# All four first u tiles of the pooling computed in attention's last slots

**Trace summary.** The page is one execution under the profiler, slowest core; times in us unless marked ns, Lnnn a source line. Parts: engine busy times, 40 slices in busy tenths (PEclk is TensorE's granted clock), DMA queues, the critical chain, the costliest instruction groups (busy, mean ns, idle before and its releaser), DMA issues. The chain is left out here.

```text
span 2283.0 us, 34443 instructions
## 1 busy us (share of the span) xinstructions
PE 2196.0 (96%) x13054; PEld 1113.6 (49%) x13054; DVE 1420.3 (62%) x2310; ACT 1138.3 (50%) x2165; POOL 1006.1 (44%) x749
## 2 busy tenths in 40 slices
PE   8999999999899899999999999899899997999998
PEld 4555555554344445545545555444465543444443
DVE  6999999987554444544544544667558884345322
ACT  7766666576773433534434534333358875334111
POOL 2988888887888102111121121266248886000000
PEclk9999999999999999999999999999999999999999
DMA  5011111033334310100100010265536654102222
GB/s 216 29 47 47 32 40 43 29 119 119 108 128 166 80 38 6 56 1 5 56 1 6 1 37 20 97 162 143 153 71 123 118 101 81 36 16 102 83 102 93
DMA packets 182172, 166.15 MB, mean 73 GB/s; under 512 B 133295, under 2 KB 153391, under 8 KB 180984
## 3 DMA queue, kind: packets, MB, share of 16 engines
q1 hardware_dynamic: 182008, 163.94, 25.6%
HBM read 96.65 MB, written 35.80 MB: 58 GB/s over the span
## 5 line engine op out<-in xcount | busy, mean ns | idle before, releaser
L1178 DVE SCALAR_TENSOR_TENSOR cv_tap_sum<-cv_glu,cv_prm,cv_tap_sum 128x1024 f32<-128x1024 f32 x326 | 418.8, 1288 | 11.9 <-ACT cv_tap_sum L666 2.4
L931 POOL TENSOR_TENSOR mixed<-mixed,cv_tap_products 128x1024 f32<-128x1024 f32 x153 | 363.9, 2378 | 77.7 <-ACT cv_tap_products L681 62.2
L100 PE MATMUL cv_proj<-H_hi,cv_w_ga 128*128 128x416 f16 (+1 forms) x640 | 216.8, 339 | 8.2 <-DVE H_lo L1151 8.2
L101 PE MATMUL cv_proj<-H_lo,cv_w_ga 128*128 128x416 f16 (+1 forms) x640 | 216.8, 339 | 0.0
L102 PE MATMUL cv_proj<-H_hi,cv_w_ga 128*128 128x416 f16 (+1 forms) x640 | 216.7, 339 | 0.0
L1900 POOL TENSOR_TENSOR gm_q_inter<-gm_q_rel,gm_block_decays 128x512 f32<-128x512 f32 x16 | 16.8, 1047 | 449.5 <-ACT gm_block_decays L1982 413.6
L100 PE MATMUL gm_vr<-gm_wvr_hi,H_hi 128*128 128x512 f16 x512 | 194.6, 380 | 0.0
L101 PE MATMUL gm_vr<-gm_wvr_lo,H_hi 128*128 128x512 f16 x512 | 194.6, 380 | 0.0
L102 PE MATMUL gm_vr<-gm_wvr_hi,H_lo 128*128 128x512 f16 x512 | 194.5, 380 | 0.0
L681 ACT ACTIVATE cv_tap_products<-cv_glu,cv_prm 128x1024 f32<-128x1024 f32 x138 | 151.6, 1138 | 35.5 <-POOL mixed L931 35.4
L2308 DVE SCALAR_TENSOR_TENSOR gm_v_r<-gm_vr,gm_v_r 128x256 f16<-128x256 f32 x68 | 28.9, 424 | 179.1 <-ACT gm_v_r L2000 177.2
(11 more groups left out here) (468 smaller groups left out, 5680.9 us busy)
## 6 DMA issues: line engine op xcount, KB each, us to landing
cv_w_stage<-conv_w SPq DMA_DIRECT2D x24, 512.0 KB, 4.0
mixed<-gla_w SPq DMA_DIRECT2D x8, 1024.0 KB, 8.0
go_rows<-h_rows SPq DMA_DIRECT2D x16, 512.0 KB, 4.2
h_rows<-go_rows SPq DMA_DIRECT2D x16, 512.0 KB, 3.2
pl_sums_a<-h_rows SPq DMA_DIRECT2D x16, 512.0 KB, 3.6
out<-pl_sums_a SPq DMA_DIRECT2D x16, 512.0 KB, 2.6
cv_tap_products<-gate_z SPq DMA_DIRECT2D x24, 256.0 KB, 4.4
mixed<-xT SPq DMA_DIRECT2D x12, 416.0 KB, 9.0
```

The lines of the kernel that those rows point to most:

```text
L100: nc.tensor.matmul(out, w_hi, x_hi, start=first, stop=False)
L101: nc.tensor.matmul(out, w_hi, x_lo, start=False, stop=False)
L931: nc.gpsimd.tensor_tensor(c_unit(U), c_unit(U), prod[:, r % 3, :], ALU.add).then_inc(s_add, 1)
L1178: nc.vector.scalar_tensor_tensor(out=acc_unit(U), in0=window(U, k), scalar=col(U // 2, k), in1=acc_unit(U), op0=ALU.mult, op1=ALU.add).the ...
```

**Old kernel.**

| what | value |
| --- | --- |
| time, median of 3 runs | 2288.2 us (2287.47 to 2290.71) |
| the profiled execution's own time | 2284.71 us |
| its span | 2283.0 us |
| TensorE (PE) busy | 2196.0 us, 96% |
| VectorE (DVE) busy | 1420.3 us, 62% |
| ScalarE (ACT) busy | 1138.3 us, 50% |
| GpSimd (POOL) busy | 1006.1 us, 44% |
| mean granted TensorE clock | 0.987 of full |

**Task.**

```python
def second_block(x, pre_norm_g, w_in, rel_bias, attn_sink, pool_w, pool_scale, w_out, post_norm_g):
        h = rmsnorm(x, pre_norm_g[l])
        proj = jnp.einsum('bsd,de->bse', h, w_in[l])
        q, k, v, g_a, u_p, g_p = jnp.split(proj, splits, axis=-1)
...
        a = banded_attention(q, k, v, rel_bias, attn_sink[l]) * jax.nn.silu(g_a)
        p = multiscale_pool(u_p, pool_w[l], pool_scale[l]) * jax.nn.silu(g_p)
        mixed = jnp.einsum('bse,ed->bsd', jnp.concatenate([a, p], axis=-1), w_out[l])
        x = x + rmsnorm(mixed, post_norm_g[l])
```

**Patch.** The last gate projection is whole in slot 30; ScalarE and VectorE treat that gate in slot 31 instead of 32. u tile 0 moves to slot 31, tiles 1 and 2 are in slot 32, tile 3 in slot 33. Tiles 0 and 1 go to `front`, tiles 2 and 3 to `lead`, which now lives on into the pooling and serves there as its y banks. The pooling begins with the gate tiles, and its ScalarE copies of the first group wait for no matmul.

```diff
-                    if u == 0 and 1 <= g <= NU // 4:
+                    if u == 0 and 1 <= g < NU // 4:
                         gate(g - 1)
+                    if W == NW - 1:
+                        gate(NU // 4 - 1)
...
-                act.wait_ge(s_up, 2)
+                act.wait_ge(s_up, 4)
...
+                        elif T == 1:
+                            pe.wait_ge(s_sg, NU // 4)
                         else:
-                            pe.wait_ge(s_sg, NU // 4)
+                            pe.wait_ge(s_ad, NU - 1)
                     for k in ks:
-                        mm = three_pass(nc, front[:, T, :], wu[0][:, k, 0:P], wu[1][:, k, 0:P], H_hi[:, k, tk(T)], H_lo[:, k, tk(T)],
+                        mm = three_pass(nc, (front, lead)[T // 2][:, T % 2, :], wu[0][:, k, 0:P], wu[1][:, k, 0:P], H_hi[:, k, tk(T)], H_lo[:, k, tk(T)],
...
-                        if g + 1 == NU // 4:
-                            project(p, g, n // 4, 1, range(2 * u, 2 * u + 4))
+                        if W == NW - 2:
+                            project(p, g, n // 4, 1, range(KT))
+                        elif W == NW - 1:
+                            next_u(0, range(KT))
...
+                    elif W == NW:
+                        next_u(1, range(KT))
+                        next_u(2, range(KT))
                     else:
-                        next_u(W - NW, range(KT))
+                        next_u(3, range(KT))
...
-        p_y = [m.ps(f"p_y{b}", [P, 512]) for b in range(2)]
+        p_y = [lead[:, b, :] for b in range(2)]
...
-            return p_u[T] if g == 0 and T < 2 else p_g[T % 2][:, :] if g == 0 else p_u[T % 2]
+            return (p_u, p_y)[T // 2][T % 2] if g == 0 else p_u[T % 2]
...
-                        if i >= 2:
-                            act.wait_ge(s_u, i - 1)
+                        if g:
+                            act.wait_ge(s_u, i + 1 - NT)
...
-                    if part == 1 and i < 2:
-                        pe.wait_ge(s_ue, i + 3)
-                    elif i >= 2 and (part or g):
+                    if i >= 2:
                         pe.wait_ge(read, i - 1)
...
-                    for T in range(NT if g else 2):
-                        project(g, T if g else T + 2, 0)
-                        if g:
-                            pooled(g - 1, T)
+                    for T in range(NT if g else 0):
+                        project(g, T, 0)
+                        pooled(g - 1, T)
```

More of the change, by code:

```diff
@@ L2870, in edge_counts, with pool_final @@
     return np.asarray(out, np.float32).reshape(1, -1)
-def pool_final(nc, ahead, w_pool_in, pool_w, pool_scale, edges, w_out, post_g, rows_in, rows_out, early_w, front, M, H_hi, H_lo):
+def pool_final(nc, ahead, w_pool_in, pool_w, pool_scale, edges, w_out, post_g, rows_in, rows_out, early_w, front, lead, M, H_hi, H_lo):
     G = len(WINDOWS)
@@ L2940, in y_bank @@
         def y_bank(g, T):
-            return p_u[T % 2] if g == G - 1 and T >= 2 else p_y[T % 2][:, :]
+            return p_u[T % 2] if g == G - 1 and T >= 2 else p_y[T % 2]
         def token_rows(dram, i, first):
@@ L3272, in program @@
         front = ctx.enter_context(nc.psum_tensor("front", [P, 2, 512], F32))
[L3273 to L3278, removed]
+        lead = ctx.enter_context(nc.psum_tensor("lead", [P, 2, 512], F32))
+        gla_out(nc, ahead, attn_first_loads(M, w_kv, w_attn), h1, (ln_g[1:2], ln_b[1:2]), h2, pre_g, gain,
+                early_w, front, lead, M, H_hi, H_lo)
+        attn_mix(nc, ahead, w_pool[0], w_attn, sink, copies, early_w, front, lead, M, H_hi, H_lo)
+        pool_final(nc, ahead, w_pool, pool_w, pool_scale, edges, w_out, post_g, h2, out, early_w, front, lead, M, H_hi, H_lo)
 def k_major(w):
```

**Forecast.** TensorE was taken to bound both stages. A new wait of 3.1 us plus 0.8 us for a possible clock fall, added to 2288.2 us, gave 2292 us, 8 times in 10 between 2288 and 2296.

**Effect.** About level: a run takes 0.21% more time than it did.

The changed kernel took 2293.99 us (median of 17 runs, 2288.09 to 2295.94) where the kernel before took 2288.17 us (17 runs, 2284.77 to 2290.71). The medians are 5.8 us apart and the means 4.9 us. The ratio, estimated over all runs, is 1.0021 with a 95% interval of 1.0014 to 1.0028, so 3.2 to 6.4 us slower. The profiled execution took 2292.94 us.

The account below looks back on a forecast made before the run.

Parts of the forecast that it names:

- Attention ends about 10.4 us later and the pooling's matmuls are 10.4 us fewer: From the pooling's start to attention's end: 48 matmuls of 0.22 us move, 10.4 us, with no TensorE gap to fill.
- The last softmax, the transposes and the last gate still finish ahead of their matmuls: Attention's end: these still finish before TensorE's matmuls need them, by the prediction's reading; no size given.
- TensorE waits about 3.1 us: Pooling's third gate tile: new wait until VectorE empties the first gate tile's bank, free at 15.3; 3.1 us.
- The fall of the clock behind the new wait: Behind the third gate tile's wait: 8 matmuls may take 0.43 instead of 0.22, 1.7 us; half chance, 0.8 us.
- within 0.2%: Whole kernel: time within 0.2% of the kernel before; chance 0.50, against 0.42 slower and 0.08 faster.
- the way described for the slower side: Whole kernel slower by over 0.2%, chance 0.42: clock falls after the new wait, 2288.2 + 3.1 + 1.7 = 2293.0 us.

**Why the prediction was right, and which two errors cancelled.**

**The main cause.** The kernel became slower by 0.21% (0.14 to 0.28) because the two u tiles that it moved ahead of the barrier (48 matmuls; the first two u tiles stood there already) had covered a chain behind it: load of the next weights, their split, three copies of u, a sum, a product. Without them TensorE reached the third gate tile 2.2 us before its bank was empty, and after that wait eight matmuls ran at 0.43 us instead of 0.22, 1.7 us more. With ScalarE's and VectorE's split of those weights moved behind the first gate tile, and nothing else of the changed kernel touched, the wait was gone, the clock of that tile was 1.00 instead of 0.76, and the time was 2288.06 us, 0.9996 of the kernel before (0.9987 to 1.0005).

**"Attention ends about 10.4 us later and the pooling's matmuls are 10.4 us fewer": right.** Attention's end grew by 10.32 us. No time was won there, since TensorE had nothing to fill: its waits of 5.8 us in slot 30 and 4.0 us at the barrier are as they were.

**"The last softmax, the transposes and the last gate still finish ahead of their matmuls": right.** TensorE has no new wait in attention. With the changed order of attention's end kept whole, only the split moved, the stretch from the end of the wait in slot 30 to the first copy of u in the pooling's second group was 65.59 us, against 65.58 us in the kernel before. With one u tile put back behind the barrier it was 65.80 us.

**"TensorE waits about 3.1 us": the right wait, too long by 0.9 us.** It was 2.20 us. The weights were taken to reach ScalarE 8.4 us into the stage, as in the trace before; in the trace after it was 7.6 us, and this is 0.8 of the 0.9 us. In the other traces with the split in its old place it was 7.7, 8.2 and 8.6 us. So this term has a spread of a microsecond over the traces, and one trace had been taken as its value. By that spread the wait would be 2.2 to 3.2 us, an estimate from the 2.20 us and the 7.6 to 8.6 us; 3.1 us lies inside it.

**The fall of the clock behind the new wait, taken at half chance as 0.8 us: it fell, and cost 1.7 us.** In the trace the third gate tile had a granted clock of 0.76. With nine matmuls of unused result put ahead of it to fill the wait, it had 1.00 and took 5.40 us instead of 7.08: 1.68 us. The price had been read rightly from the fall behind the barrier; only its chance was halved.

The two errors, 0.9 us too much and 0.9 us too little, cancelled by luck; the mechanism was right. The sum forecast was 3.9 us; in the traces the stretch from slot 30 to the pooling's second group has 4.02 us more; the times have 4.8 us (3.2 to 6.4). The prediction gave "within 0.2%" the larger chance (0.50 against 0.42 for slower). The ratio came out at 0.21%, just past that line, by the way described for the slower side (the clock falls as well); its interval, 0.14 to 0.28%, has the line inside it, so which side is true isn't settled.

**What stays open.** There is one trace for each kernel. Whether the clock falls behind that wait in every execution isn't shown; the changed kernel's 17 runs go from 2288.09 to 2295.94 us. A kernel in which VectorE emptied the first gate bank later, so that the wait grew to 4.99 us, had a stretch 3.2 us longer in its trace, but its time, 1.0022 (1.0014 to 1.0031) of the kernel before, can't be told from the changed kernel's.

**What to carry to other kernels.**

Work that is moved ahead of a barrier may have been covering a load behind it: before moving it, follow the first chain of the next stage (load, split, copies, sum, bank freed) and compare its end with the time at which the bounding engine will now arrive. A wait of the bounding engine is then priced together with the clock behind it; here 2.2 us of wait cost 3.9 us. Moving a piece of work that stands in the chain but is needed late (the split of the next group's weights) removed the whole loss, where the moved matmuls as such were worth nothing.

**What the hardware showed that was not expected.**

A wait of 2.20 us, after 12.2 us of matmuls without a gap, was followed by a fall to the lower of TensorE's two levels: starts 0.43 us apart instead of 0.22, 1.2 GHz instead of 2.4, the same two spacings as behind the 4.0 us at the barrier. The Trainium skill, "TensorE: Matmul & The Clock Gate", section "Part 1: The HAM clock gate", says that the gate has just these two states; the trace agrees, with one matmul in between at the change. Behind a wait of 0.85 us in the kernel with fillers the clock was 1.00, and behind the old 1.65 us wait, later in the changed kernel's trace, the matmuls went on 0.22 us apart.

The part ahead of slot 30 has the same instructions in all six kernels and yet ended between 1907.66 and 1914.21 us in their traces, a spread of 6.6 us. From the first copy of u in the pooling's second group to the span's end the six took 309.54 to 309.59 us. So a difference of 2 or 3 us in one stretch can be read from a pair of traces, within the microsecond by which the load's landing varies, and is hardly to be seen in a dozen times of the whole kernel.
